# Latent attention in another order, with its rope part in 64 rows

## The edit

The query's latent product comes before keys and values; the first keys stand between its two token blocks. The query's half for heads 0-3 is followed by the attention of heads 0-3, as chains woven into the steps of the second half; the attention of heads 4-7 is woven into the output projection, which now takes weight units 0-3 for both blocks and then 4-7 for both. Probabilities and their transposes share one place, with room for four pieces, and VectorE copies the transposes once all of them are made; the latter two hold for the two attentions of the second block too. The rotated query holds two heads in 128 rows without zeros between, and a rope product uses 64 rows; the pair of heads that is issued together lies in different banks.

```diff
+        w_dq = plan.weights(d["mla_w_dq"][0], [(0, BANK)])
         w_ukv = [plan.weights(d["w_ukv"], [(c, c + D)]) for c in (0, D)]
-        w_dq = plan.weights(d["mla_w_dq"][0], [(0, BANK)])
...
-            qrT = sb("m_qrT", [P, 8, TOK], F32, scope)
+            qrT = sb("m_qrT", [P, 4, TOK], F32, scope)
-            m_p = sb("m_p", [P, 2, D], F32, scope)
+            m_p = sb("m_p", [P, 3 * D], F32, scope)
...
+        def att_items(stage, b, g, slot):
+            a0, a1, a2, a3 = ((f"att{k}", stage, b, g, slot) for k in range(4))
+            return [a0, 1, a1, 3 + b, a2, 1, a3]
...
+        def fill(units, *cues):
+            def work_():
+                for cue in cues:
+                    plan.step()
+                    plan.pump()
+                    for j, _ in units:
+                        plan.need(j)
+                    while cue[0] in TAKES and not plan.pair_free():
+                        plan.step()
+                        plan.turn()
+                    plan.emit(cue)
                     plan.turn()
+            return work_
...
-        g = Group(("ql",), nT, n_arrival("mla"), ql_items)
+        order = [(0, i) for i in range(4)] + [fill(w_ukv[0], ("kT", 0, 0), ("kT", 0, 1))] + [(1, i) for i in range(4)]
+        g = Group(("ql",), nT, n_arrival("mla"), ql_items, order=order)
         groups["ql",] = g.add(w_dq, [(0, BANK, "Q")])
         plan.group(g)
-        plan.step()
         plan.emit(("post_load", "mla_out"))
-        plan.finish()
+        fill(w_ukv[0], ("v", 0, 0), ("v", 0, 1))()
+        plan.used(w_ukv[0])
+        fill(w_ukv[1], ("kT", 1, 0), ("kT", 1, 1), ("v", 1, 0), ("v", 1, 1))()
+        plan.used(w_ukv[1])
         for half_, units in enumerate(w_uq):
+            for b in range(NB):
+                while ("qlT", b) not in plan.emitted:
+                    plan.step()
+                    plan.turn()
+                fill(units, ("qr", half_, b))()
+            fill(units, ("qn", half_, 0), ("qn", half_, 1))()
+            plan.used(units)
+            fill([], ("qr_turn", half_, 1), ("qr_turn", half_, 0))()
+            for b in (1, 0):
+                plan.chain(2, *att_items("mla", b, half_, 2 * half_ + b))
             plan.step()
-        pipeline(att_cues("mla"))
+            plan.turn()
...
-        g = Group(("mla_out",), nT, o_arrival, add_chain("mla_out", True, "f3"), 7)
+        order = [(b, i) for i0 in (0, 4) for b in range(NB) for i in range(i0, i0 + 4)]
+        g = Group(("mla_out",), nT, o_arrival, add_chain("mla_out", True, "f3"), 4, order)
...
+                if stage == "mla":
+                    for c in range(2):
+                        two = [s[:, score_slot(stage, 2 * c + r), :] for r in range(2)]
+                        for r in range(2):
+                            h_ = 4 * g + 2 * c + r
+                            e.matmul(two[r], qT[:, h_, cols(b)], kT[:, h_, 0:nk], start=True, stop=False, skip_group_check=True)
+                        for r in range(2):
+                            rr = slice(64 * r, 64 * r + 64)
+                            ins = e.matmul(two[r], qrT[rr, 2 * g + c, cols(b)], krT[rr, 0:nk], start=False, stop=True,
+                                           skip_group_check=True)
...
-                pT = work[:, slot, :].rearrange("p (n q) -> p n q", q=P)
-                e.wait_ge(turned_out.sem, turned_out.after(event))
+                pT = att_pT(stage, b, slot)
+                e.wait_ge(turned_out.sem, turned_out.after(("pT", stage, b, g, b)))
```

More of the change, by code:

```diff
@@ L115, with __init__ @@
 class Group:
-    def __init__(self, name, source, arrival, chain, lag=None):
+    def __init__(self, name, source, arrival, chain, lag=None, order=None):
         self.name, self.source, self.arrival, self.chain, self.lag = name, source, arrival, chain, lag
+        self.order = order
         self.emptied_by = lambda b: [c for c in chain(b) if isinstance(c, tuple) and c[0] in EMPTIES][0]
@@ L136, in __init__ @@
         self.steps, self.active, self.emitted = [], [], set()
-        self.units, self.n_split, self.n_used = [], 0, 0
+        self.units, self.n_split, self.n_used, self.over = [], 0, 0, set()
         self.pair_of, self.holders, self.next_pair = {}, [None] * 3, 0
@@ L224, in used @@
     def used(self, units):
-        for j, _ in units:
-            assert j == self.n_used
+        self.over |= {j for j, _ in units}
+        while self.n_used in self.over:
             self.n_used += 1
@@ L231, in group @@
         lag = n if g.lag is None else min(g.lag, n)
-        order = []
-        for i in range(n + lag):
+        order = g.order or []
+        for i in range(0 if g.order else n + lag):
             if i < n:
@@ L237, in group @@
                 order.append((1, i - lag))
-        for b, i in order:
+        for turn in order:
+            if callable(turn):
+                turn()
+                continue
+            b, i = turn
             if i == 0:
@@ L626, in build @@
         ffn_groups(2, f_w[2], d["ffn_post_g"][1, 0], "mla")
-        plan.step()
[L630 to L639, removed]
-                    plan.turn()
[L641 to L644, removed]
@@ L645, in build @@
-        plan.pump()
+        def fill(units, *cues):
[9 more added lines that the diff above has]
+                    plan.emit(cue)
+                    plan.turn()
+            return work_
         def ql_items(b):
@@ L667, in build @@
-            plan.used(units)
-            plan.pump()
-        pipeline(att_cues("mla"))
+            for b in range(NB):
[8 more added lines that the diff above has]
+                plan.chain(2, *att_items("mla", b, half_, 2 * half_ + b))
@@ L671, in o_arrival @@
+            plan.step()
+            plan.turn()
         def o_arrival(b, kt):
-            event = ("att3", "mla", b, kt // 4, kt // 4 % 2)
+            event = ("att3", "mla", b, kt // 4, 2 * (kt // 4) + b)
             return event, pairs.sem(event), pairs.emptied(event)
-        g = Group(("mla_out",), nT, o_arrival, add_chain("mla_out", True, "f3"), 7)
+        order = [(b, i) for i0 in (0, 4) for b in range(NB) for i in range(i0, i0 + 4)]
+        g = Group(("mla_out",), nT, o_arrival, add_chain("mla_out", True, "f3"), 4, order)
@@ L762, in parts, with score_tiles, score_slot, att_place @@
             return [t[:, j % SPLIT, 0:a * w].rearrange("p (a w) -> p a w", a=a) for t in (w_hi, w_lo)]
-        def score_tiles(event, b):
+        def score_tiles(stage, event, b):
             nk = (b + 1) * P
             p = pairs.place(event)
+            if stage == "mla":
+                return ps[:, 2 * p * BANK:(2 * p + 2) * BANK].rearrange("p (h k) -> p h k", h=4)[:, :, 0:nk], nk
             return ps[:, 2 * p * BANK:2 * p * BANK + 4 * nk].rearrange("p (h k) -> p h k", h=4), nk
-        def att_p(stage, slot, nk):
-            return (m_p if stage == "mla" else x_p)[:, slot, 0:4 * nk].rearrange("p (h k) -> p h k", h=4)
+        def score_slot(stage, k):
+            return 2 * (k % 2) + k // 2 if stage == "mla" else k
+        def att_place(stage, b, slot):
+            if stage == "mla":
+                at = 3 * BANK * (slot // 2) + BANK * b
+                return m_p[:, at:at + BANK * (b + 1)]
+            return x_p[:, slot, 0:BANK * (b + 1)]
+        def att_p(stage, b, slot):
+            return att_place(stage, b, slot).rearrange("p (h k) -> p h k", h=4)
+        def att_pT(stage, b, slot):
+            return att_place(stage, b, slot).rearrange("p (n q) -> p n q", q=P)
+        def att_stat(slot, k):
+            c0 = 16 + 16 * (slot // 2) + 4 * k
+            return stat[:, slot % 2, c0:c0 + 4]
         def pair_rows(h_, k):
@@ L936, in att_scores @@
                 event = ("att0", stage, b, g, slot)
[L937 to L942, removed]
+                if stage == "mla":
+                    for pair in range(2):
+                        e.wait_ge(pairs.sem(("kT", g, pair)), pairs.emptied(("kT", g, pair)))
+                        e.wait_ge(pairs.sem(("qn", g, pair)), pairs.emptied(("qn", g, pair)))
+                    e.wait_ge(tbank.sem(("qrT", g, b)), tbank.emptied(("qrT", g, b)))
+                    for k in range(b + 1):
                         e.wait_ge(act_out.sem, act_out.after(("krT", k)))
@@ L954, in att_scores @@
                 take_pair(event)
-                s, nk = score_tiles(event, b)
-                for k in range(4):
+                s, nk = score_tiles(stage, event, b)
+                if stage == "mla":
+                    for c in range(2):
[7 more added lines that the diff above has]
+                                           skip_group_check=True)
+                for k in range(4 if stage != "mla" else 0):
                     h_ = 4 * g + k
[L958 to L961, removed]
+                    if stage == "fox":
                         e.matmul(s[:, k, :], qz[:, h_, cols(b)], fkT[:, h_ // 2, 0:nk], start=True, stop=False, skip_group_check=True)
@@ L971, in att_turn @@
```

(37 more changed lines are left out.)

## The program it belongs to

```
n  = rms_norm(h, mix_pre_g);  c, k_rope = shared latents of an earlier layer
kv = (c @ w_ukv)            -> 8 heads x (128 key + 128 value columns)
q  = (rms_norm(n @ w_dq, q_norm_g) @ w_uq) -> 8 heads x (128 + 64 rope columns)
s  = (q_nope k_nope^T + rope(q_rope) k_rope^T) * scale, causal, blocks of 128 queries
o  = softmax(s) @ v;  h = h + rms_norm(o @ w_o, mix_post_g)
```

## The kernel as it stood

| | us |
|---|---|
| median of 3 runs | 1774.41 (1774.01 to 1775.38) |
| the profiled execution: its time | 1770.51 |
| the profiled execution: its span | 1768.7 |
| TensorE busy | 1636.0 (92%) |
| VectorE busy | 1049.3 (59%) |
| ScalarE busy | 782.9 (44%) |

### Profiler output for the unedited kernel

One profiled execution on the slowest core, in us unless ns is written; L12 is line 12 of the kernel. 1 busy time (PEld: TensorE's weight loads), 2 busy tenths in 40 slices (PEclk: granted clock), 3 DMA queues, 4 the chain that ended last, 5 costly groups with the idle time before them and its releaser, 6 DMA issues.

```text
span 1768.7 us, 19735 instructions
## 1 busy us (share of the span) xinstructions
PE 1636.0 (92%) x7758; PEld 1348.1 (76%) x7758; DVE 1049.3 (59%) x1357; ACT 782.9 (44%) x1049; POOL 112.5 (6%) x149
## 2 busy tenths in 40 slices
PE   5999996699999799998789999999997878999998
PEld 4888784578888688886678888888876647878887
DVE  6555578556664755637547563766467644565653
ACT  5444554345453544436435443544354423444442
POOL 2000006000000100001000000000021200010000
PEclk9999998899999899999889999999998858999999
DMA  7655565336655545645306564665473401456552
GB/s 228 195 185 175 182 202 181 128 96 202 191 191 160 167 145 189 206 151 167 131 28 213 185 205 152 205 191 186 148 201 107 143 1 39 176 166 192 189 168 83
DMA packets 132941, 285.15 MB, mean 161 GB/s; under 512 B 11298, under 2 KB 25888, under 8 KB 132848
## 3 DMA queue, kind: packets, MB, share of 16 engines
q1 hardware_dynamic: 129728, 275.35, 48.7%
q0 software_dynamic: 2640, 7.59, 1.5%
q10 hardware_dynamic: 480, 0.93, 0.1%
HBM read 282.78 MB, written 1.06 MB: 160 GB/s over the span
## 4 chain that ended last, share of the span: by engine, by line
PE 77%; DVE 12%; ACT 5%; issue 3%; POOL 1%; DMA 1%; DVEq 0%; ACTq 0%; POOLq 0%
PE ps L794 23%; PE ps L796 23%; PE ps L795 23%; DVE w_lo L1329 5%; PE ps L784 3%; ACT w_hi L1067 3%; PE ps L999 1%; DVE gained L1352 1%; PE ps L963 1%; PE ps L962 1%; DMA g_v<-in_gmlp_w_s 1%; ACT work L1094 1%; POOL stat L1896 1%; ACT nT_hi L1078 0%; PE ps L864 0%
## 5 line engine op out<-in xcount | busy, mean ns | idle before, releaser
L1329 DVE TENSOR_TENSOR w_lo<-w_raw,w_hi 128x1024 fp32r<-128x1024 f32 (+2 forms) x525 | 646.7, 1239 | 439.3 <-ACT w_hi L1067 424.1
L1067 ACT ACTIVATE w_hi<-w_raw 128x1024 fp32r<-128x1024 f32 (+2 forms) x525 | 548.0, 1053 | 490.2 <-PE ps L796 479.0
L794 PE MATMUL ps<-w_hi,nT_hi 128*128 128x512 f32 (+2 forms) x1504 | 580.2, 386 | 10.8 <-DVE w_lo L1329 9.2
L796 PE MATMUL ps<-w_hi,nT_lo 128*128 128x512 f32 (+2 forms) x1504 | 568.0, 378 | 0.0
L795 PE MATMUL ps<-w_lo,nT_hi 128*128 128x512 f32 (+2 forms) x1504 | 567.5, 377 | 0.0
L794 PEld LDWEIGHTS ps<-w_hi,nT_hi 128*128 128x128 f32 x1504 | 287.7, 191 | 62.6 <-DVE w_lo L1329 11.8
L796 PEld LDWEIGHTS ps<-w_hi,nT_lo 128*128 128x128 f32 x1504 | 286.7, 191 | 52.1
L795 PEld LDWEIGHTS ps<-w_lo,nT_hi 128*128 128x128 f32 x1504 | 287.5, 191 | 47.8
L794 PE MATMUL ps<-w_hi,f_hT_hi 128*128 128x512 f32 x528 | 209.3, 396 | 0.0
L796 PE MATMUL ps<-w_hi,f_hT_lo 128*128 128x512 f32 x528 | 208.4, 395 | 0.0
L795 PE MATMUL ps<-w_lo,f_hT_hi 128*128 128x512 f32 x528 | 208.3, 394 | 0.0
(11 more groups left out here) (304 smaller groups left out, 1219.3 us busy)
## 6 DMA issues: line engine op xcount, KB each, us to landing
w_raw<-in_ffn_w_gate SPq DMA_DIRECT2D x132, 512.0 KB, 4.3
w_raw<-in_ffn_w_up SPq DMA_DIRECT2D x132, 512.0 KB, 4.6
w_raw<-in_ffn_w_down SPq DMA_DIRECT2D x132, 512.0 KB, 3.9
w_raw<-in_w_in SPq DMA_DIRECT2D x36, 512.0 KB, 3.5
w_raw<-in_gmlp_w_in SPq DMA_DIRECT2D x32, 512.0 KB, 4.1
w_raw<-in_gmlp_w_out SPq DMA_DIRECT2D x16, 512.0 KB, 4.3
w_raw<-in_mla_w_o SPq DMA_DIRECT2D x8, 512.0 KB, 4.1
w_raw<-in_w_out SPq DMA_DIRECT2D x8, 512.0 KB, 4.8
```

The lines of the kernel that those rows point to most:

```text
L794: e.matmul(dst, x[0], w[0], start=start, stop=False, skip_group_check=True)
L796: return e.matmul(dst, x[1], w[0], start=False, stop=stop, skip_group_check=True)
L1067: e.activation(w_hi[:, j % SPLIT, 0:a * w], w_raw[:, j % RAW, 0:a * w], ACT.Copy).then_inc(hi_made.sem, hi_made.mark(j))
L1329: e.tensor_tensor(w_lo[:, j % SPLIT, 0:a * w], w_raw[:, j % RAW, 0:a * w], hi.bitcast(F32), ALU.subtract).then_inc(lo_made.sem, lo_made.ma ...
```

## Forecast, written ahead of the run

TensorE's waits for VectorE, not weights, were taken as the limit in latent attention and its output projection. Terms 4 + 8 + 2 + 1 + 4 + 1 - 3 = 17 us gave 1757 us, range 1747 to 1768.

## Measured

Run time went down by 1.1%.

The kernel after takes 1753.45 us (median of 4 runs, 1752.27 to 1755.48), 0.9889 of the time before (95% interval 0.9877 to 0.9901): 21 us, or 1.1%, faster. The time before is now the median of 4 runs, 1774.53 us. The profiled execution of the kernel after took 1752.27 us with a span of 1750.5 us, against 1768.7 us before.

A forecast was written before the change was run, and what follows sets the result against it.

The forecast's parts named there:

- The main mechanism: Latent attention and its output projection: the change keeps the products and moves them into gaps where TensorE waits for VectorE.
- Softmax: Heads 0-3 get the query's second half over it, heads 4-7 half the output projection: 8 of 10.4 us of waits filled.
- Clock: Latent attention stretch: a TensorE that rests less keeps its clock; of about 9 us shortfall, 4 come back.
- Query latent first: Key products between the query's two token blocks, value and key products behind: 4 of 5.5 us waiting for normalised latent filled.
- Rope wait: TensorE's waits for the rotated rope columns in latent attention: 2 of 3.4 us saved.
- Smaller gaps: The smaller TensorE gaps in the latent attention stretch: 1 us saved.
- Rope in 64 rows: Rope products of block 1, 8 x 0.43 = 3.4 us: in 64 rows two heads may overlap, 1 us saved.
- The output projection's first block only four units ahead of the second: First block finishes four weight units ahead instead of seven, so its norm is less covered: 3 us charged.
- The way in which it could have ended slower: Weight splits and softmax steps share in-order queues; softmaxes stay exposed, weight units come late: about 1780 us; slower, chance 0.07.

## Afterwards

### Why the prediction was right

It said 1757 us in a range of 1747 to 1768; the kernel took 1753.45, 21 us less than the 1774.5 before. The main mechanism was right; that the sum came so close is in part luck, as one term that failed, for the query latent, was made up by three that were too cautious. The main cause is that TensorE now has weight products to do while VectorE and ScalarE make the softmax. With the attention of heads 0-3 and of heads 4-7 each finished before the next weight product starts, and all else as after, the kernel took 1768.2 us, and the stretch of latent attention and the feed-forward behind it took 294.63 us, against 278.18 with the cover and 295.64 before. So the cover is worth 14.8 of the 21 us by the times and 16.5 of 17.5 by the traces, with the other parts of the change in place. Of these parts only the order of the query's latent product was undone by itself; all together, without the cover, they left the traced stretch 1.0 us shorter than before.

Term by term, each against the kernel before:

- Softmax, 8 of 10.4 us taken as covered. Right, a little small, by 1.9 us: TensorE's waits for softmax rows and their transposed copies fell from 11.4 to 1.5 us. One softmax, read as 7.0 us, left a wait of 6.3 us where it was uncovered. Uncovering heads 0-3 alone made the stretch 8.3 us longer, uncovering both 16.5, so the cover of heads 0-3 is worth about 8.3 us and that of heads 4-7 the other 8.2, clock included.
- Clock, 4 us taken. It was more: TensorE's busy time in the stretch fell by 5.15 us although it did the same products, and the score products, whose rope part changed, gave nothing to that (see below). The clock follows from the gaps: before, TensorE stood still for 5.8 us and then ran its transposes and the first value products of block 0 at 0.50, 1.2 GHz; after, it worked on and those of heads 4-7 ran at 1.00, 2.4 GHz. The kernel before with useless matmuls in four of its gaps, nothing moved, got the useful work in the stretch done in 6.7 us less of busy time. The Trainium skill, "TensorE: Matmul & The Clock Gate", Part 1, says that "the default state is throttled, and activity releases the throttle"; these traces agree, 0.50 behind the gap of 5.8 us and 1.00 where weight products stand in its place.
- Query latent first, 4 of 5.5 us taken. This step failed. The wait for the normalised latent did not shrink but grew, from 5.5 to 6.6 us, which is 5.1 us short of the term: the gap behind the second token block went from 4.3 to 1.5 us, and one of 5.0 us opened behind the first block, as the two key products that stand there last only 3.1 us (815.62 to 818.70). TensorE's transposes of the latent, with the gap ahead of each in brackets, behind the second block before, then behind the first and the second after:

```profile
841.05 1.11 PE L784 MATMUL ps<-cst,m_nat 128*128 128x128 f32 x4 [4.32 <-DVE m_nat L1576]
```

```profile
823.73 1.11 PE L815 MATMUL ps<-cst,m_nat 128*128 128x128 f32 x4 [5.03 <-DVE m_nat L1606]
...
836.74 0.66 PE L815 MATMUL ps<-cst,m_nat 128*128 128x128 f32 x4 [1.53 <-DVE m_nat L1606]
```

  From 823 to 829 us, behind that new gap, the granted clock is 0.50. With keys and values first again and all else as after, the stretch was 4.9 us longer, through waits for the residual sum (3.0 us) and for the latent's remainder (2.2 us). Part of that is that variant's own, so the order is worth at most 4.9 us, and not by the way that was forecast.
- Rope wait, 2 of 3.4 us taken. The wait is gone, and 1.5 us for the copied rope rows came in its place: 1.9 us.
- Smaller gaps, 1 us taken. Too little: a gap of 2.0 us ahead of the first score product is gone, and the small ones at the entry and among keys and values went from 1.6 to 1.1 us, together 2.5 us.

```profile
PE ps L959 <- issue: 2.0, 1, 2.0
```

- Rope in 64 rows, 1 us taken. It gave nothing. The timelines of four heads, after and then before, run from the first score product to the first of what follows; products of 256 columns belong to block 1, of 128 to block 0:

```profile
873.06 1.03 PE L992 MATMUL ps<-m_kT,m_qT 128*128 128x256 f32 x4
874.02 0.70 PE L995 MATMUL ps<-krT,m_qrT 64*128 64x256 f32 x4
874.65 1.13 PE L992 MATMUL ps<-m_kT,m_qT 128*128 128x256 f32 x4
875.71 0.70 PE L995 MATMUL ps<-krT,m_qrT 64*128 64x256 f32 x4
876.35 0.71 PE L992 MATMUL ps<-m_kT,m_qT 128*128 128x128 f32 x4
...
878.47 0.50 PE L825 MATMUL ps<-w_hi,nT_hi 128*128 128x512 f32 x1
```

```profile
868.64 0.39 PE L959 MATMUL ps<-m_kT,m_qT 128*128 128x128 f32 x2
...
870.43 0.39 PE L959 MATMUL ps<-m_kT,m_qT 128*128 128x128 f32 x2
...
882.64 0.60 PE L959 MATMUL ps<-m_kT,m_qT 128*128 128x256 f32 x2
883.07 0.59 PE L960 MATMUL ps<-krT,m_qrT 128*128 128x256 f32 x2
...
886.09 0.59 PE L959 MATMUL ps<-m_kT,m_qT 128*128 128x256 f32 x2
```

  Start to start, four rope records take 0.63 us (874.02 to 874.65) where twice 0.43 would be 0.86, so the pair does overlap. But the four 128-row records behind them take 1.06 us instead of 0.86. Four heads of block 1 take 3.29 us against 3.45, both at a granted clock of 1.00. In block 0, with half the columns, they take 2.12 us (876.35 to 878.47) against 1.79 before (868.64 to 870.43). If heads 0-3 do as heads 4-7, that is 2 x (0.33 - 0.16), about 0.34 us lost. The Trainium skill, "TensorEngine Tiling (Array Packing)", Key Properties, says that changing the tiling mode drains TensorE; the trace agrees, with weight loads that stand 0.33 us at the changes around the 256-column products:

```profile
874.02 0.30 PEld L995 LDWEIGHTS ps<-krT,m_qrT 64*128 64x128 f32 x4 [0.33 <-issue]
874.65 0.73 PEld L992 LDWEIGHTS ps<-m_kT,m_qT 128*128 128x128 f32 x4 [0.33 <-issue]
```

- The output projection's first block only four units ahead of the second, 3 us charged. Too much: the waits for the residual sum and the norm behind the projection are 1.8 us after, 1.0 before, so 0.8 us.

The way in which it could have ended slower, softmax steps and weight splits blocking each other in the queues of VectorE and ScalarE, did not come: TensorE waits for no weight unit in the stretch after, and neither softmax stayed exposed. The sum of 17 us fits the traced stretch, 17.46 us: the 5.1 us missing at the query latent are made up by the softmax (1.9 us), the smaller gaps (1.5) and the charge for the output projection (2.2). The timed 21 us lie above both, with an interval of 17.6 to 21.8 us (0.9877 and 0.9901 of 1774.5). The two profiled spans differ by 18.2 us. The other 3 us are a matter of which executions were profiled: that of the kernel before, 1770.51 us, took 4.0 us less than its median, that of the kernel after 1.2 us less than its own.

### What to carry to other kernels

When an engine waits for a chain on other engines, give it independent work from the stage before or behind it, and count the slow work behind the gap with the gap: here two uncovered softmaxes cost 16.5 us of traced time, of which 12.5 were longer gaps and 4.0 slower TensorE work. Before filling one gap by moving work, look at what the moved work covered where it stood: the wait for the query latent went from behind the second block to behind the first. Halving the rows of a small matmul can be eaten up by the changes between full and half rows: here, with a change every four records, 0.16 us were won with 256 columns and 0.33 lost with 128, for four heads each. Grouping all full-row products first would make the changes fewer; that was not tried.

### What was not expected of the hardware

Useless matmuls in four gaps made the kernel before faster, to 0.9955 of its time (0.9937 to 0.9972): of 15.25 us of them 12.4 stood where TensorE stood still anyway, and the other 2.8 us cost less than the 6.7 us of busy time that the clock gave back. And two 64-row products side by side took 0.63 us instead of 0.86, with 0.2 us of it given back at the next full-row product.
